# Ten modulation units a layer: contraction blocks summed on VectorE, partitions added on TensorE

## The edit

Units 14 to 23 change form. VectorE multiplies each of a unit's eight contraction blocks (128x256) by the condition's column and sums them into one 128x256 tile for each of the two conditions, two operations a block, spread over up to three steps ahead of the unit's own step. TensorE then takes the two sums, 128 channels at a time, as weights and multiplies them with a column of ones. The `raw` buffer is released by the last sum. The transposition on VectorE falls away; the bias is added from PSUM.

```diff
+SUM_MOD = 14
+def sum_parts(br):
+    parts, ready = {}, 0
+    for step, items in enumerate(FILL[br]):
+        for kind, q in items:
+            if kind == "mod" and q >= SUM_MOD:
+                steps = list(range(max(ready, step - 3), step))
+                for k in range(KD):
+                    parts.setdefault(steps[k * len(steps) // KD], []).append((q, k))
+                ready = step
+    return parts
...
+        mod_sums = [[at(f"mod_sum{b}{w}", [P, 256], offset=BASE + 85504 + 1024 * (2 * b + w)) for w in range(2)] for b in range(2)]
+        mod_sums_2 = [at("mod_sum_c", [P, 256], offset=CACHE), at("mod_sum_s", [P, 256], offset=STATE0)]
+        def sum_home(i):
+            return mod_sums[i % 2] if i >= 18 else mod_sums_2
+        def sum_before(i):
+            return i - (2 if i >= 20 else 1 if 14 < i < 18 else i)
...
-                return [(mod_mm, counts(li)(mod_mm, MOD_ORDER.index(i) + 1))]
+                return [(mod_sum, counts(li)(mod_sum, i - SUM_MOD + 1))] if i >= SUM_MOD else [(mod_mm, counts(li)(mod_mm, MOD_ORDER.index(i) + 1))]
...
-                def mod_direct(i):
-                    mod_rows(li, i, mod_col(i))
+                def mod_summed(i):
+                    pe.wait_ge(mod_sum.sem, now(mod_sum, i - SUM_MOD + 1))
+                    for m in range(2):
+                        for w, total in enumerate(sum_home(i)):
+                            c0 = mod_col(i) + 2 * m + w
+                            last = mm(ps[:, c0:c0 + 1], total[:, m * P:(m + 1) * P], ones[:, 0:1], start=True, stop=True)
+                    last.then_inc(mod_mm.sem, 1)
...
-                def take_direct(i):
+                def sum_part(i, k):
+                    u = UNIT_AT[li, "mod", i]
+                    if k == 0:
+                        ve.wait_ge(raw_loaded[HOME[u]].sem, loaded_count(u))
+                        if sum_before(i):
+                            ve.wait_ge(mod_mm.sem, now(mod_mm, sum_before(i) + 1))
+                    for w, total in enumerate(sum_home(i)):
+                        weights, by = raw[HOME[u]][:, 256 * k:256 * k + 256], cond[:, KD * w + k:KD * w + k + 1]
+                        if k == 0:
+                            ins = ts(total[:], weights, by, None, ALU.mult)
+                        else:
+                            ve.wait_ge(vstep.sem, sum_step[w])
+                            ins = stt(total[:], weights, by, total[:], ALU.mult, ALU.add)
+                        if k < KD - 1:
+                            ins.then_inc(vstep.sem, 1)
+                            sum_step[w] = step()
+                    if k == KD - 1:
+                        ins.then_inc(mod_sum.sem, 1)
+                def take_summed(i):
                     ve.wait_ge(mod_mm.sem, now(mod_mm, i + 1))
-                    V.transpose(mod_turned[:, 2:4, :].rearrange("p b r -> p (b r)"), ps[:, mod_col(i):mod_col(i) + 64]).then_inc(vstep.sem, 1)
-                    ve.wait_ge(vstep.sem, step())
-                    tt(mod[:, 2 * i:2 * i + 2, :], mod_turned[:, 2:4, 0:2],
+                    c0 = mod_col(i)
+                    tt(mod[:, 2 * i:2 * i + 2, :], ps[:, c0:c0 + 4].rearrange("p (m w) -> p m w", m=2),
                        vcol[:, BMOD + 2 * i:BMOD + 2 * i + 2].unsqueeze(2).to_broadcast([P, 2, 2]), ALU.add).then_inc(mod_done.sem, 1)
...
                         if br == 1 and 1 <= i <= 4 * T:
                             probs_normed(head0 + i - 1)
+                        for q, k in SUM_PARTS[br].get(i, ()):
+                            sum_part(q, k)
                         for kind, q in filling(br, i):
```

More of the change, by code:

```diff
@@ L275 @@
 FILL = {br: fill_order(br) for br in (1, 2, 3)}
+def sum_parts(br):
[8 more added lines that the diff above has]
+    return parts
+SUM_PARTS = {br: sum_parts(br) for br in (1, 2, 3)}
 FILLS = [("gate", c) for c in range(EARLY)]
@@ L352, in build @@
         cache = at("cache", [P, 928])
+        STATE0 = top[0]
         state0 = at("state0", [P, 2, 2, 64])
@@ L523, in build @@
         ahead_done = Signal("modulation_ahead", 4)
+        mod_sum = Signal("mod_summed", 24 - SUM_MOD)
         mvec_t, mvec_done = Signal("mod_vectors_transposed"), Signal("mod_vectors_ready")
@@ L1100, in fill @@
                         pe.wait_ge(sig.sem, now(sig, count))
-                    mod_form = mod_direct if item[0] == "mod" and item[1] >= DIRECT_MOD else mod_unit
+                    mod_form = mod_summed if item[0] == "mod" and item[1] >= SUM_MOD else mod_unit
                     {"gate": gate_chunk, "branch": branch_chunk, "mod": mod_form, "mod_row": mod_transpose}[item[0]](item[1], **part)
@@ L2119, in _ @@
             step = Steps()
+            sum_step = [0, 0]
             def take_vectors(li):
@@ L2387, in attention @@
                             if kind == "mod" and q >= DIRECT_MOD:
-                                take_direct(q)
+                                take_summed(q)
                             if kind == "mod_row":
```

## What the kernel has to compute

```python
def modulation(cond, w_mod, b_mod):                    # cond (1024,), w_mod (1024, 6144)
    m = jax.nn.silu(cond) @ w_mod + b_mod
    return jnp.split(m[..., None, :], 6, axis=-1)

shift1, scale1, gate1, shift2, scale2, gate2 = modulation(cond, p['w_mod'], p['b_mod'])
h = rmsnorm(x, p['g_mix']) * (1 + scale1) + shift1
# retention, windowed, differential and latent attention from h @ w_in, each projected and gated
x = x + gate1 * mixed
h2 = rmsnorm(x, p['g_ffn']) * (1 + scale2) + shift2
# ... gated MLP with a convolution
x = x + gate2 * ((jax.nn.silu(gg) * a) @ p['w_down'])
```

## The kernel as it stood

| what | value |
|---|---|
| time, median of 3 runs | 2323.56 us (2323.31 to 2325.69) |
| profiled execution, its span | 2320.6 us |
| PE (TensorE) busy | 2286.9 us, 99%, 17116 instructions |
| PEld (TensorE weight loads) | 2061.5 us, 89% |
| DVE (VectorE) | 1272.8 us, 55%, 2230 instructions |
| ACT (ScalarE) | 926.8 us, 40% |
| POOL (GpSimd) | 747.8 us, 32% |
| chain of work that ended last | PE 92%, DVE 3%, ACT 3% |
| granted TensorE clock | 9 tenths or more in all 40 slices |

### One profiled run, no edit

One profiled execution on the slowest core, in us unless ns is written; L12 is line 12 of the kernel. 1 busy time (PEld: TensorE's weight loads), 2 busy tenths in 40 slices (PEclk: granted clock), 3 DMA queues, 4 the chain that ended last, 5 costly groups with the idle time before them and its releaser, 6 DMA issues.

```text
span 2320.6 us, 40593 instructions
## 1 busy us (share of the span) xinstructions
PE 2286.9 (99%) x17116; PEld 2061.5 (89%) x17116; DVE 1272.8 (55%) x2230; ACT 926.8 (40%) x1767; POOL 747.8 (32%) x498
## 2 busy tenths in 40 slices
PE   7999999999999999999999999999999999999998
PEld 6888898888989998998988879888889899899897
DVE  4446458644336763763663473685444467547556
ACT  3335346633335331331363352555442443223223
POOL 0331321111333544543422303121123435544442
PEclk9999999999999999999999999999999999999999
DMA  9313222223232324223242142222232332222211
GB/s 326 130 57 122 75 95 81 78 75 122 96 115 73 91 91 128 73 91 123 78 143 69 39 134 91 86 67 92 74 110 84 108 91 74 75 71 77 87 60 68
DMA packets 221907, 221.62 MB, mean 96 GB/s; under 512 B 10583, under 2 KB 191391, under 8 KB 221471
## 3 DMA queue, kind: packets, MB, share of 16 engines
q1 hardware_dynamic: 212999, 193.77, 26.2%
q10 hardware_dynamic: 8727, 25.27, 3.2%
HBM read 209.90 MB, written 9.11 MB: 94 GB/s over the span
## 4 chain that ended last, share of the span: by engine, by line
PE 92%; DVE 3%; ACT 3%; issue 1%; POOL 1%; DMA 0%; SPq 0%; POOLq 0%; DVEq 0%; ACTq 0%
PE ps L896 50%; PE ps L1027 12%; PE ps L1562 11%; PE ps L1484 4%; PE ps L1168 3%; PE ps L1185 2%; PE ps L916 1%; PE ps L1129 1%; PE ps L1144 1%; PE ps L992 1%; PE ps L1114 1%; PE ps L1150 1%; PE ps L1386 1%; PE ps L907 1%; POOL w_lo L855 1%
## 5 line engine op out<-in xcount | busy, mean ns | idle before, releaser
L855 POOL TENSOR_TENSOR w_lo<-raw,w_hi 128x512 fp32r<-128x512 f32 (+1 forms) x486 | 737.6, 1548 | 1550.7 <-ACT w_hi L1634 996.8
L896 PE MATMUL ps<-h_hi,w_hi 128*128 128x320 f32 (+2 forms) x2368 | 615.2, 312 | 0.0
L896 PE MATMUL ps<-h_lo,w_hi 128*128 128x320 f32 (+2 forms) x2368 | 607.0, 309 | 0.0
L896 PE MATMUL ps<-h_hi,w_lo 128*128 128x320 f32 (+2 forms) x2368 | 606.7, 309 | 0.0
L896 PEld LDWEIGHTS ps<-h_hi,w_hi 128*128 128x128 f32 x2368 | 412.8, 188 | 7.1 <-issue 4.6
L896 PEld LDWEIGHTS ps<-h_lo,w_hi 128*128 128x128 f32 x2368 | 413.4, 188 | 0.2
L896 PEld LDWEIGHTS ps<-h_hi,w_lo 128*128 128x128 f32 x2368 | 413.3, 188 | 0.0
L1634 ACT ACTIVATE w_hi<-raw 128x2048 fp32r<-128x2048 f32 (+2 forms) x110 | 203.8, 1852 | 268.5 <-PE ps L1562 94.6
L1562 PE MATMUL ps<-w_hi,a_hi 128*128 128x512 f32 x440 | 172.3, 392 | 0.6 <-POOL w_lo L855 0.6
L2646 DVE TENSOR_SCALAR conv<-u_pad,vcol 128x642 f32<-128x642 f32 x88 | 90.1, 1024 | 150.9 <-ACT u_pad L2071 149.3
L1562 PE MATMUL ps<-w_lo,a_hi 128*128 128x512 f32 x440 | 171.3, 389 | 0.0
(11 more groups left out here) (347 smaller groups left out, 3474.0 us busy)
## 6 DMA issues: line engine op xcount, KB each, us to landing
raw<-in_w_mod SPq DMA_DIRECT2D x44, 1024.0 KB, 5.1
raw<-in_w_up SPq DMA_DIRECT2D x88, 512.0 KB, 4.8
raw<-in_w_gate SPq DMA_DIRECT2D x32, 1024.0 KB, 5.3
raw<-in_w_in SPq DMA_DIRECT2D x16, 1024.0 KB, 5.2
raw<-in_w_down SPq DMA_DIRECT2D x16, 1024.0 KB, 5.1
w_br<-in_w_branch ACTq DMA_DIRECT2D x8, 1024.0 KB, 4.9
raw<-in_w_out SPq DMA_DIRECT2D x8, 1024.0 KB, 5.0
raw<-in_w_down SPq DMA_DIRECT2D x8, 768.0 KB, 4.4
```

Source lines behind the costliest of these rows:

```text
L855: ins = nc.gpsimd.tensor_tensor(w_lo[part_slot(li, s)][:, c0:c1], raw[HOME[u]][:, c0:c1], w_hi[part_slot(li, s)][:, c0:c1].bitcast(F32), A ...
L896: ins = mm(out, w_at(w_hl[wi]), at_(x_hl[xi]), start=first and q == 0, stop=final and q == 2)
```

## A guess before measuring

The prediction took TensorE to bound the kernel wherever the change acts: 2323.6 us, less 2 for TensorE's lighter form, plus 20 lost to VectorE's sums in the differential attention, gives 2341 us, 8 times in 10 between 2328 and 2358.

## Timing with the edit

Run time went up by 1.1%.

| what | before | after |
|---|---|---|
| time, median of 4 runs each | 2323.72 us | 2350.29 us (2348.29 to 2350.44) |
| ratio, 95% interval | | 1.011 (1.0098 to 1.0123) |
| profiled execution, its span | 2320.6 us | 2348.7 us |
| PE busy | 2286.9 us | 2296.0 us, 15996 instructions |
| DVE busy | 1272.8 us | 1400.9 us |

The kernel is 26.6 us slower. TensorE has 1,120 instructions less and is still busy 9.1 us longer, and idle 19.0 us longer (span minus PE busy: 33.7 before, 52.7 after).

What follows compares the result with a forecast made beforehand.

Steps and rivals of the forecast that it cites:

- 0.8 us of free time in a step of 5 us: Differential attention: VectorE busy 15.6 to 17.8 of 20 us, so 0.8 us free a step, against 6.6 us of VectorE work.
- About 10 us lost a layer: Differential attention: about 20 us of sums meet 9 us of idle time, losing about 10 us a layer, 20 in both.
- From the fifth step on: Differential attention: the stretch where about 20 us of sums were to exceed VectorE's 9 us of idle time.
- more while GpSimd runs: VectorE's sums: a unit takes over 7.5 us beside GpSimd, as means rise from 0.89 to 0.97 and 1.24.
- About a microsecond of slack: Differential attention: scores wait for exponents, those for VectorE's row maxima; VectorE's lag reaches TensorE after about a microsecond.
- A unit is 7.5 us: VectorE: 16 operations on 128x256 take 7.5 us a unit, spread over three steps, 2.5 us in each.
- About 0.1 us back in each unit: TensorE: new form 0.85 to 0.95 us against 1.03, so about 0.1 us a unit, about 2 us for 20 units.
- The strongest way to the other side: Differential attention: slack larger than read, sums only fill VectorE's waits; TensorE's 2 us, perhaps 4, remain: 2320 us.

## Review

### Why the prediction came near, and which step was short

The prediction was 2341 us (2328 to 2358); measured was 2350.3. Its way was right and its sum 9 us short.

- **Main cause: VectorE's sums do not fit into the steps of the differential attention.** The prediction said so, from 0.8 us of free time in a step of 5 us. Shown: with the four units a layer of that attention back in the direct form, and the six of the latent attention still summed, the kernel took 2321.2 us, none of the loss; with all ten in the new form but one block summed in place of eight it took 2314.1 us.
- **"About 10 us lost a layer" by waits: near.** TensorE was idle 9.6 us in the differential attention of each layer, against 0.8 before, so 8.8 more.
- **The step that failed: the loss was taken for waits alone.** The granted clock was in no term of the sum. In and behind the waits it went from 2.4 to 1.2 GHz, for 13.7 us in each layer. Another 3.4 us of low clock at the end of the attention, where TensorE does not wait, come and go in the kernel before as well: it had them in one of its two layers, the changed kernel in both. The second layers, which both have them, give the account: the differential attention grew by 13.5 us, 8.8 of them idle time, and with the 0.9 us that TensorE's lighter form gave back in four units 5.6 us are left for slower products. Taken for both layers, that is 17.6 us of waits and 11.2 of slower products. With 1.8 for the low clock at the end of the first layer's attention and 1.3 of added idle time in the latent attention, less 4.4 for the lighter form, it comes to 27.5 us, where the profiled executions are 28.1 apart.
- **What a higher clock would give back is not shown by that account.** In a kernel with half of the sums two layers with nearly the same idle time (3.0 and 3.5 us) differed by 10.2 us of low clock and by 4.2 us in length, so there the clock had a price. With all of the sums kept, and products that nothing reads put into the two longest waits, the clock stayed up at that place, and the kernel took 2345.2 us, 5 less, by intervals that overlap at their edges; the attention became 2.8 and 0.3 us shorter in the two layers, and 1.8 of the 2.8 is the low clock at its end, which did not come there. So much of that time would otherwise be spent waiting for VectorE. The Trainium skill (TensorE: Matmul & The Clock Gate, "Why this matters for your kernels") says that idle gaps between bursts of matmuls bring the clock down. The trace agrees for the direction, as the clock fell 0.7 us into a wait of 2.58 us that came 0.5 us behind one of 0.94; each is shorter than the gap that the page names, at the end of the attention it fell with no wait at all, and here the measurement decides.
- **"From the fifth step on": wrong place.** The sum put all of the loss on the full heads (rows of 640 elements), which begin with the fifth step of that attention; the first four have heads of 128. The first unit, in just those steps, cost most: put back into the direct form, with the other nine of the layer summed, it left the kernel at 2333.7 us, 8.3 less a layer. Its 16 operations are spread over two steps and not three; eight of them held VectorE's queue for 6.6 us; four of these ran beside GpSimd's subtraction, and two of the four took 1.5 us in place of 0.48. No run separates the two causes. The prediction allowed "more while GpSimd runs", with means of 0.97 and 1.24 against 0.89 for 128x640; on a 128x256 operation it is threefold. The Trainium skill (SBUF — State Buffer, "Who interferes with whom") states that a VectorE instruction with two SBUF inputs contends with a GpSimd instruction that reads SBUF; the trace agrees, 1.50 against 0.48 us.
- **"About a microsecond of slack": not measured by itself, and nothing speaks against it.** With 9 in place of 16 operations a unit there the time was 2324.6 us, the same as before the change (ratio 1.0003).
- **"A unit is 7.5 us" of VectorE: somewhat too much.** VectorE's busy time in that attention grew by 26.2 and 25.5 us for four units, 6.5 us each. The unit's operations overlap: one of 0.48 us starts 0.40 behind the other.
- **"About 0.1 us back in each unit": too small.** It is 0.81 against 1.03 us, 0.22 a unit, 4.4 us in all, against 2 in the sum. This error went the other way. In the latent attention six units gave back 0.7 to 0.8 us and not 1.3, as TensorE was idle 0.65 us longer there.
- **The strongest way to the other side**, that the sums only fill VectorE's waits and the time ends at 2320, is what happens in the latent attention alone: summed only there, 2321.2 us.

What stays open: why the clock fell in one layer of the kernel with half of the sums and not in the other, after waits of 1.31 and 1.32 us; how much of the first unit's cost is its two steps and how much GpSimd; and how the loss would split if the clock held in the whole attention, as products that hold it there were only tried at the first unit.

### What to carry to other kernels

Work moved to an engine with idle time is free only as far as each step of the pipeline has that idle time: VectorE was busy 55% on average, but 78 to 89% in windows of 20 us of the one attention where the sums added 26 us a layer. Ask it step by step, and by the queue: everything behind the new operations in the same queue comes later, and another order only chose another wait. If the moved work makes the matmul engine wait, look at its clock behind the waits too: here it was at 1.2 GHz for 13.7 us a layer. And compare stretches only after a look for low clock that the change did not bring, such as the 3.4 us at the end of this attention. Here the same change applied to the latent attention alone keeps the small gain (2321.2 against 2323.1 us).

### What the runs showed of the hardware that was not expected

- The granted clock fell to 1.2 GHz 0.7 us into a wait of 2.58 us, which followed a wait of 0.94 us and 0.5 us of products, and stayed there for 10.2 us though TensorE was busy again after the first 1.9 of them. With half of the sums left out it fell 1.4 us behind the end of a wait of 1.31 us in one layer, while TensorE did products with one moving column, and held behind one of 1.32 us with the same products in the next.
- It also fell to 1.2 GHz for 3.4 us with no wait of TensorE in the 15 us before, 0.5 and 1.1 us behind the end of a run of products with two moving columns (2.3 us long; the changed kernel's first layer and the second of the kernel before). The first layer of the kernel before has the same products and kept its clock.
- A 128x256 SCALAR_TENSOR_TENSOR on three SBUF tensors took 0.48 us alone, with the next one starting after 0.40, and 1.5 us while GpSimd subtracted 128x512 tiles, about as long as one of GpSimd's own operations (mean 1.55 us).
- Eight float32 instructions with 128-column weights and one moving column took 0.81 us together, 0.1 us each: less than 64 instructions of 32-column weights in four column groups, 1.03 us.
